# Blockwise transposes on VectorE for the experts of a two-layer diffusion backbone, with routing from the logits

## What was changed

The change does four things. (1) The full transposes on TensorE (`turn_hidden` there, `turn_gathered`) go. VectorE transposes the hidden values and the fetched tokens in blocks of 32x32 from SBUF to SBUF, in place of its copy out of PSUM. (2) A block transpose leaves the quarter of a partition group where it is, so the contraction index is laid over the partitions in another order, and the weight rows are loaded to match: partition p of a w1 or w3 piece holds row 8p + i (before 128i + p), and partition p of a w2 piece two neighbouring rows of its own run of 12 or 16 rows. (3) The fetch of tokens is in quarters of a row: three indirect DMAs of 128 x 1 KB per expert in place of one of 128 x 4 KB, with a table three times as long; `slot_tokens` makes it with 12 products, and it now runs behind `gate(0)`. (4) The two experts are chosen from the logits; the softmax, which only the weights need, is moved behind expert 0's tokens on ScalarE and into the expert stage on VectorE. Two filling products (`keep_busy`) go.

```diff
                 kind, n, i = at
                 lo, width = HALVES[n % NSB]
                 dst = piece_at(q)
+                src = a["moe_" + kind][0, bass.ds(e, 1)]
                 if kind == "w2":
-                    rows = bass.ds(e * E_FF + lo + 256 * i, 256)
-                    src = a["moe_w2"][0].rearrange("e f n -> (e f) n")[rows, :]
-                    src = src.rearrange("(p k) n -> p k n" if width == 2048 else "(k p) n -> p k n", p=P)
-                    dst = dst.rearrange("p (k n) -> p k n", k=2)
+                    dst = dst.unsqueeze(1)
+                    src = src[:, lo:lo + width, :].rearrange("e (p i k) n -> e p i (k n)", p=P, k=2)[:, :, i]
                 else:
                     dst = dst[:, 0:width].unsqueeze(1)
-                    src = a["moe_" + kind][0, bass.ds(e, 1), P * i:P * i + P, lo:lo + width].rearrange("e p n -> p e n")
+                    src = src.rearrange("e (p b) n -> e p b n", p=P)[:, :, i, lo:lo + width]
+                src = src.rearrange("e p n -> p e n")
                 sp.dma_start(dst, src).then_inc(piece_landed[q % RAW], 16)
...
             def gather(it):
-                if it:
-                    pool.wait_ge(ga_ready, 2 * it)
-                pool.indirect_dma_start(gathered, None, h_rows[:, :],
-                                        bass.IndirectOffsetOnAxis(ap=token_of[:, it:it + 1], axis=0)).then_inc(gathered_in, 16)
+                if it > 1:
+                    pool.wait_ge(he_ready, it + 1)
+                else:
+                    pool.wait_ge(ga_ready, 2)
+                for t in range(TG):
+                    at = (it // NE * TG + t) * NE + it % NE
+                    pool.indirect_dma_start(gathered[:, 256 * t:256 * t + 256], None, h_rows.rearrange("t (q n) -> (t q) n", q=4),
+                                            bass.IndirectOffsetOnAxis(ap=token_of[:, at:at + 1], axis=0)).then_inc(gathered_in, 16)
...
             for c in range(DC):
                 for g in range(G):
-                    last = mm(bank[5 + c // 4][:, P * (c % 4):P * (c % 4) + P], h_tok[:, g, P * c:P * c + P], e0_onehot[:, g, :],
+                    last = mm(bank[5 + c // 4][:, P * (c % 4):P * (c % 4) + CAP], h_tok[:, g, :].rearrange("p (n b) -> p b n", b=DC)[:, c], e0_onehot[:, g, :],
                               c % 4 == 0 and g == 0, g == 1)
...
-            pe.wait_ge(he_ready, 2)
-            gate(0, range(DC))
-            up(0)
-            for n in range(1, N_ALL):
+            for n in range(N_ALL):
                 before, it = n - 1, (n - 1) // NSB
-                gate(n, range(TURN_AFTER))
-                pe.wait_ge(ehid, n)
-                turn_hidden(before)
-                if before % NSB == 0:
-                    pe.wait_ge(y_taken, it + 1)
-                    if it < NE - 1:
-                        pe.wait_ge(gathered_in, 16 * it + 16)
-                        turn_gathered((6, 7))
-                gate(n, range(TURN_AFTER, DC))
-                pe.wait_ge(ehT_taken, n)
-                if n < N_ALL - 1:
+                if n % NSB == 0:
+                    pe.wait_ge(he_ready, 2 + n // NSB)
+                gate(n, range(DC))
+                if n == 0:
+                    pe.wait_ge(token_ready, 2)
+                    mm(bank[7][:, 48:56], ones[:, :], chosen[:, 0, :], True, False)
+                    mm(bank[7][:, 48:56], ones[:, :], chosen[:, 1, :], False, True)
+                    slot_tokens(TABLE_AT).then_inc(rank_ready, 1)
+                if n:
+                    pe.wait_ge(ehT_taken, n)
+                if n and n < N_ALL - 1:
                     if before % NSB == 0:
-                        pe.wait_ge(he_ready, 2 * it + 4)
+                        pe.wait_ge(y_taken, it + 1)
                     downs(before, range(HALVES[before % NSB][1] // 256), hidT)
                 up(n)
+            pe.wait_ge(y_taken, NE)
             downs(N_ALL - 2, range(2), hidT)
-            pe.wait_ge(ehid, N_ALL)
-            turn_hidden(N_ALL - 1)
...
-            def take_hidden(n, dst):
+            def turn_hidden(n, dst):
 
                 width = HALVES[n % NSB][1] // 4
-                dve.tensor_copy(dst[:, 0:TG * width].rearrange("p (t n) -> p t n", t=TG), up_place[:, :, 0:width]).then_inc(ehT_taken, 1)
+                dve.transpose(dst[:, 0:TG * width].rearrange("p (t m r) -> p t m r", t=TG, r=32),
+                              e_hid[:, 0:TG * width].rearrange("p (t r m) -> p t m r", t=TG, r=32)).then_inc(ehT_taken, 1)
+
+            def turn_tokens(buffer):
+
+                dve.transpose(heT[:, buffer, :, 0:CAP].rearrange("p b (t r) -> p t b r", t=TG),
+                              gathered[:, 0:TG * 256].rearrange("p (t r b) -> p t b r", t=TG, r=32)).then_inc(he_ready, 1)
```

More of the change, by code:

```diff
@@ L110, in constants @@
     put("iota", np.broadcast_to(t, (P, P)))
+    put("quarter", np.arange(P)[:, None] // 32)
     put("token", np.arange(P)[:, None] + P * np.arange(G)[None, :])
@@ L1705, in _ @@
             add_shift(3, 1, 1)
-            act.activation(unread[:, :], eps[:, :], ACT.Exp)
-            act.wait_ge(lg_max, 1)
-            for g in range(G):
-                last = act.activation(pr[:, g, :], lg[:, g, :], ACT.Exp, bias=small[:, g, 1:2], accum_out=small[:, g, 2:3])
-            last.then_inc(lg_exp, 1)
             for j in range(4):
@@ L1724, in take_tokens @@
                 act.wait_ge(ga_ready, turned)
-                act.copy(heT[:, buffer, 4 * half:4 * half + 4, :], place.rearrange("p (a b) -> p a b", a=4)).then_inc(he_ready, 1)
+                act.copy(heT[:, buffer, 4 * half:4 * half + 4, 0:CAP],
+                         place.rearrange("p (a b) -> p a b", a=4)[:, :, 0:CAP]).then_inc(he_ready, 1)
             def gate_silu(n):
@@ L1748, in _ @@
                 take_tokens(1 + half, half, bank[5 + half], 0)
+            act.activation(unread[:, :], eps[:, :], ACT.Exp)
+            act.wait_ge(lg_max, 1)
+            for g in range(G):
+                last = act.activation(pr[:, g, :], lg[:, g, :], ACT.Exp, bias=small[:, g, 1:2], accum_out=small[:, g, 2:3])
+            last.then_inc(lg_exp, 1)
             for n in range(N_ALL):
                 it = n // NSB
-                if n % NSB and it < NE - 1:
-                    for half in range(2):
-                        take_tokens(2 * it + 3 + half, half, bank[6 + half], (it + 1) % 2)
                 act.wait_ge(used, pieces_end("w1", n))
@@ L1771, in _ @@
                 with act.Fori(0, (ROUNDS - 1) * NE) as it:
-                    for half in range(2):
-                        take_tokens(count_at(it, 2, 2 * NE + 1 + half), half, bank[3 + half], 0)
                     for h in range(NSB):
```

131 lines of the change are left out of this document (60 added, 71 removed).

## The computation

```python
def moe_swiglu(h, router, w1, w3, w2):
    probs = jax.nn.softmax((h @ router).astype(F32), axis=-1)
    top_p, top_i = lax.top_k(probs, TOP_K)                      # TOP_K = 2
    top_p = top_p / jnp.sum(top_p, axis=-1, keepdims=True)
    combine = jnp.sum(jax.nn.one_hot(top_i, N_EXPERTS, dtype=F32) * top_p[..., None], axis=-2)
    out = jnp.zeros_like(h)
    for e in range(N_EXPERTS):                                  # 8 experts
        out = out + combine[..., e:e + 1].astype(h.dtype) * swiglu(h, w1[e], w3[e], w2[e])
    return out                                                  # swiglu: (silu(h @ w1) * (h @ w3)) @ w2
```

## The kernel as it stood

| what | value |
|---|---|
| median of 3 runs | 1546.61 us (1546.2 to 1547.01) |
| the profiled execution, whole | 1544.73 us |
| its span, first to last instruction | 1542.9 us |
| TensorE busy | 1504.9 us, 98% of the span |
| VectorE / ScalarE busy | 403.9 us / 329.1 us |
| moved by DMA | 500.83 MB, mean 325 GB/s |
| the expert stage's first product | at 631.02 us |
| SyncE's last output issue | at 1537.82 us |

### Its profile

The page is one execution under the profiler, slowest core; times in us unless marked ns, Lnnn a source line. Parts: engine busy times, 40 slices in busy tenths (PEclk is TensorE's granted clock), DMA queues, the critical chain, the costliest instruction groups (busy, mean ns, idle before and its releaser), DMA issues.

```text
span 1542.9 us, 35421 instructions
## 1 busy us (share of the span) xinstructions
PE 1504.9 (98%) x16583; PEld 925.3 (60%) x16583; DVE 403.9 (26%) x665; ACT 329.1 (21%) x544; POOL 27.1 (2%) x43
## 2 busy tenths in 40 slices
PE   6999999999999989999999999999999999999997
PEld 4975898999789779543543543444444444444344
DVE  1464454444764774100000000000000000002022
ACT  2444343334663543300000000000000000000011
POOL 0000000000010010000000000000000000000000
PEclk9999999999999999999999999999999999999999
DMA  9489678665359115899999999999999999999991
GB/s 363 174 303 388 251 277 323 228 237 187 141 203 351 53 50 223 317 415 418 391 417 402 395 417 391 393 417 400 393 416 394 395 415 393 400 405 383 406 415 43
DMA packets 128869, 500.83 MB, mean 325 GB/s; under 512 B 9503, under 2 KB 15822, under 8 KB 104142
## 3 DMA queue, kind: packets, MB, share of 16 engines
q1 hardware_dynamic: 118766, 477.97, 79.2%
q0 software_dynamic: 4560, 16.26, 3.0%
q10 hardware_dynamic: 5392, 4.28, 0.8%
HBM read 485.61 MB, written 12.87 MB: 323 GB/s over the span
## 4 chain that ended last, share of the span: by engine, by line
PE 61%; DVE 1%; ACT 1%; issue 0%; DVEq 0%; ACTq 0%
PE banks L753 59%; PE banks L1282 1%; PE banks L1245 0%; ACT hT L1429 0%; DVE ring L2109 0%; DVE arena L2318 0%; ACT arena L1791 0%; ACT L1706 0%; DVE arena L2282 0%; DVE arena L2146 0%; PE banks L1144 0%; DVE arena L2151 0%; DVE recurrent_out_low L2154 0%; DVE hT L2289 0%; DVEq L133 0%
## 5 line engine op out<-in xcount | busy, mean ns | idle before, releaser
L753 PE MATMUL banks<-pieces,arena 128*32 128x256 f32 (+2 forms) x11520 | 870.9, 465 | 0.0
L753 PEld LDWEIGHTS banks<-pieces,arena 128*32 128x32 f32 x11520 | 372.7, 110 | 487.5 <-issue 371.6
L2254 DVE TENSOR_TENSOR arena<-arena,banks 128x1152 f32<-128x1152 f32 (+1 forms) x16 | 24.9, 1555 | 744.1 <-PE banks L753 702.9
L1730 ACT ACTIVATE arena<-banks 128x1152 f32<-128x1152 f32 (+1 forms) x16 | 20.6, 1290 | 519.6 <-PE banks L753 519.6
L753 PE MATMUL banks<-input_high,dense_high 128*128 128x256 f32 x352 | 100.6, 286 | 0.1
L753 PE MATMUL banks<-input_low,dense_high 128*128 128x256 f32 x352 | 99.6, 283 | 0.0
L753 PE MATMUL banks<-input_high,dense_low 128*128 128x256 f32 x352 | 99.5, 283 | 0.0
L1980 DVE TENSOR_TENSOR dense_low<-ring,dense_high 128x1024 fp32r<-128x1024 f32 x66 | 79.8, 1223 | 16.4 <-ACT dense_high L1531 16.4
L1531 ACT CAST dense_high<-ring 128x1024 fp32r<-128x1024 f32 x66 | 68.8, 1047 | 17.1 <-DMA ring<-in_ffn_w 8.8
L753 PEld LDWEIGHTS banks<-input_high,dense_high 128*128 128x128 f32 x352 | 67.4, 192 | 6.4 <-issue 6.3
L753 PE MATMUL banks<-input_high,ring_rounded 128*128 128x256 f32 (+1 forms) x384 | 68.3, 279 | 0.3 <-DVE latent_query_low L1911 0.3
(11 more groups left out here) (267 smaller groups left out, 1331.8 us busy)
## 6 DMA issues: line engine op xcount, KB each, us to landing
pieces<-in_moe_w SPq DMA_DIRECT2D x240, 1024.0 KB, 10.1
pieces<-in_moe_w SPq DMA_DIRECT2D x128, 768.0 KB, 7.2
ring<-in_w_ada SPq DMA_DIRECT2D x24, 2048.0 KB, 13.0
ring<-in_ffn_w SPq DMA_DIRECT2D x15, 2048.0 KB, 12.4
ring<-in_hg_w_f SPq DMA_DIRECT2D x4, 2048.0 KB, 7.8
expert_rows<-arena POOLq DMA_DIRECT2D x13, 512.0 KB, 10.5
ring<-in_mla_w_o SPq DMA_DIRECT2D x2, 2048.0 KB, 19.6
ring<-in_hg_w_i SPq DMA_DIRECT2D x2, 2048.0 KB, 8.5
```

Source lines behind the costliest of these rows:

```text
L753: return pe.matmul(o_, lhsT=l, rhs=r, start=start, stop=stop, skip_group_check=True)
L1730: act.activation(e_silu[:, 0:TG * width].rearrange("p (t n) -> p t n", t=TG), gate_place[:, :, 0:width], ACT.Silu).then_inc(esilu, 1)
L2254: dve.tensor_tensor(e_hid[:, 0:TG * width].rearrange("p (t n) -> p t n", t=TG), e_silu[:, 0:TG * width].rearrange("p (t n) -> p t n", t=TG ...
```

## A guess before measuring

TensorE was taken to bound the kernel. Transposes -29.8, table +3.7, routing -2.8 and step +0.6 summed to -28.3 us: 1516.4 for the profiled execution, 1518.3 for the median, range 1512 to 1530.

## On the chip

The edit saved 1.5% of the run time.

The changed kernel takes **1522.77 us**, median of 3 runs (1522.06 to 1523.62), where the kernel before took 1546.61: ratio 0.9846, 95% interval 0.9824 to 0.9869. Its profiled execution took 1522.77 us with a span of 1521.0; before it was 1544.73 and 1542.9, so 22.0 us less. The prediction was 1518.3 us, range 1512 to 1530. The sign and most of the size are right; between the medians the gain falls 4.5 us short.

A forecast was written before the change was run, and what follows sets the result against it.

The forecast's parts named there:

- TensorE sets the pace and the loads follow: Expert stage: TensorE never waits on a weight piece; loads move 402 GB/s of 418 available, a distance of 4%.
- The transposes leave TensorE: Expert stage: removing the turns' transposes from TensorE's path saves 29.8 us, including 0.1 us at each of 16 places.
- Table products: Behind `gate(0)`: fourteen added products with 8 columns, for overflow count and table, cost 3.7 us on the path.
- The routing: Before the experts: choosing from logits starts expert 0's token collection earlier, 2.7 us, plus 0.1 for a narrower copy: -2.8 us.
- The collection's stationary read: Collection of expert 0's tokens: reading stationary matrices with a step of eight numbers costs 0.6 us, between 0 and 3.9.
- Do the loads keep up?: Expert stage: an expert of 108.5 us asks 415 GB/s against 418; holds by under 1%, with 14 us of cushion.
- the first rival: Expert stage: rows far apart drop loads to 405 GB/s, giving 7 us of new waits on pieces, 1525 us; chance 0.15.
- The fetches at nothing: Expert stage: 21 indirect DMAs of 128 KB replacing 7 of 512 KB cost nothing, as GpSimd mostly waits.
- VectorE hidden: Expert stage: VectorE's block transpose, at least 1.8 us, hides behind the next gate; TensorE waits only above 13.7 us.

The follow-up runs named there:

- e3: Changed kernel with each of VectorE's 16 block transposes of hidden values done twice: 1524.15 us, ratio 0.9861.
- e4: Kernel before with only the routing part of the change (experts chosen from the logits, softmax moved): 1543.53 us, ratio 0.998.
- e2: Changed kernel with the two filling products put back ahead of the counting products: 1525.48 us, ratio 0.9862.
- e9: Changed kernel with the collection's stationary rows dense and GpSimd's plain copy held back until the collection is over: 1518.16 us, ratio 0.9823.
- e10: Changed kernel with dense collection rows, the plain copy held back, and table products 128 columns wide: 1516.98 us, ratio 0.9812.
- e12: e9 with the narrow table products done twice: 1522.73 us, ratio 0.9845.
- e1: Changed kernel with the collection's stationary rows dense and GpSimd's plain copy made as soon as the rows are there: 1521.01 us, ratio 0.9835.
- e5: Changed kernel with the twelve table products written 128 columns wide instead of 8: 1521.24 us, ratio 0.9838.
- e8: Changed kernel with 48 extra loads of 256 KB that nobody needs, 12.6 MB in all, in the expert stage: 1543.6 us, ratio 0.9978.
- e7: Changed kernel with weight rows loaded in an order close to the old one, results wrong, only time of use: 1523.47 us, ratio 0.9861.
- e11: Changed kernel run once more, unchanged: 1523.98 us, ratio 0.9852.

## Afterwards

### Why the prediction was right, and what it missed

- **What bounds.** "TensorE sets the pace and the loads follow": right. After the change TensorE still waits for no piece, and with VectorE's transposes doubled (e3) still for none of these.
- **The transposes leave TensorE**, -29.8: right, 30.0 as the remainder. An expert takes 108.41 us, forecast 108.5: 3.93 saved where the rows of its two turns had 3.64, so the 0.1 us that I added for each of the 16 places is 0.14. (The 1.14 us for the nine transposes of half 14 do not follow from 17 to 9, which gives 1.06; that is 0.1 us.) This one step carries the result.
- **Table products**, +3.7: 3.2 measured.
- **The routing**, -2.8: the collection began 3.73 us after the first token transposes (623.60 - 619.87) where before it was 6.52. The term holds as a whole. The early routing alone (e4) gave 1.9 of it; by e2, 0.4 are the two filling products, and the rest, 0.5, goes with the two counting products that left.
- **The collection's stationary read**, +0.6 between 0 and 3.9: this is the term that was mis-sized. From its start to ScalarE's last copy it takes 7.97 us, not 4.5: +3.5 over the sum. I took the price from the nearest rows, transposes that read every second number (8 bytes) and cost 16% more, and carried it to a step of 32 bytes. e9 gives the price of that step as 4.1 us, twice the dense read, which is the upper bound that I had written down and set aside. The Trainium skill, SBUF — State Buffer, "Door 1: The DMA port swizzle", was cited for that bound: leaving a 16-byte line at each access has a penalty. The trace agrees with it in direction, 7.94 against 3.81 us; that the cause is the 16-byte line no run here shows, since only steps of 8 and of 32 bytes were timed.
- **The clock** is the term that the prediction did not have, 4.2 us. It read the granted clock as 1.00 in every row of before and took it for a constant, while two of its own edits, the strided read and fourteen products of 8 columns, changed what the array does. The first of the falls goes with the strided read: all seven profiles that have it show the fall, and e9, e10 and e12, dense and without a wait, do not. In e1, dense but behind a wait of 2.55 us, a fall came as well. The second needs narrow products (gone in e5), but in e9 the same narrow products brought none; they did so behind another fall, or in a stretch twice as long (e12).
- **Do the loads keep up?** "It holds by under 1%": right, 414 to 415 GB/s asked against 417 to 418 (e8). The result, 1522.77, lies nearer to the first rival's 1525 than to my 1518.3, but none of that rival's waits is in the trace, and e7 refutes its reason. Its neighbourhood is an accident of two other losses.
- **The fetches at nothing, VectorE hidden**: right, no wait of TensorE names either. The block transpose itself took 2.79 us, 1.6 times the copy, where I had thought of 1.8 us as the least; it is hidden all the same.

Sum of the misses against the profiled execution (1516.4 forecast, 1522.77 measured, 6.3 us): way to the first weights +3.3, clock +4.2, table -0.5, transposes -0.2, behind the last issue -0.5. The other way round, the execution of before that the sum was made against lay 1.9 us under its median and that of after on its own, so between medians 4.5 are left.

The transposes' term in this sum is a remainder that uses the clock's price, so the sum closes by construction; the length of an expert is its independent check. That the total came within 4.5 us is no luck in its largest term, but the range held the result because it was wide enough for two losses that it had not been made for.

What stays open: when exactly the clock falls, and why the narrow products needed another fall ahead of them. Each row on it comes from one execution, though the changed kernel, e2, e3, e7, e8 and e11, which share the pattern, all show both falls.

### What to carry to other kernels

When a layout is chosen to please one operand, look at who else reads it: products whose stationary operand had a step of 32 bytes ran at half the pace, while ScalarE's copy, which had to be made anyway, writes it dense in the same 1.07 us. When an edit puts narrow or slow products into a row, count the products behind them at the lower clock as part of its price; the same products made wider cost 0.1 us and brought no fall. And when work leaves the engine that sets the pace, first compute what rate it will ask of the loads: here 29.8 us could be taken, and hardly 1% is left to take.

### What the hardware showed that I had not expected

- 32 rows of products with 128x128 fp32 stationary matrices read with a step of eight numbers: 7.94 us; dense: 3.81 us (e9, e10). The strided pace is the same ahead of and behind the fall of the clock (ScalarE's copies at 4.16 and 7.97 us).
- The granted clock fell to 1.2 GHz while TensorE counted as busy for 9.38 of 10 us and for 4.00 of 4 us, and the cost in that execution fell on the weight products behind the slow ones: 2.5 and 1.7 us.
- Products of 128 columns took 2.92 us where 8 columns took 2.82, 24 rows each (e5).
- Beside a GpSimd copy from SBUF to SBUF (2 x 1.96 us) two VectorE operations took 4.05 us that take 0.37 otherwise (e1, e9).
- A block transpose in fp32 took 2.79 us for 128x1536, 2.27 for 128x1152, 1.56 for 128x768; the copy of 128x1536 out of PSUM took 1.76.
